# Decode-sample attention cut into four groups, spread over four prompt tiles

**Profile.** How to read it: one execution, slowest core, us unless ns; L and a number is a source line. 1 busy time by engine, 2 the same in 40 slices (tenths; PEclk the granted TensorE clock), 3 DMA queues, 4 the chain that set the end, 5 groups by cost and what they waited for, 6 DMA issues and landing times.

```text
span 1734.6 us, 22786 instructions; the slowest of 8 cores (1726.3 to 1734.6 us)
## 1 busy us (share of the span) xinstructions
PE 1083.4 (62%) x7568; PEld 716.2 (41%) x7655; DVE 685.9 (40%) x1134; ACT 530.1 (31%) x1369; POOL 76.9 (4%) x159
## 2 busy tenths in 40 slices
PE   0310155688646665666777687668767767876795
PEld 0200143356323333443455355445634544544452
DVE  0101334435345555452544346243535533452312
ACT  0200133224225557233234224322322332242211
POOL 2300000000042110000000000000000000000000
PEclk9955587788866665788899888889888888988898
DMA  9999960231342110101532351154126124421452
GB/s 151 149 129 129 123 139 1 85 122 50 103 125 55 54 54 25 49 25 49 196 121 73 110 210 70 53 206 155 50 91 249 49 74 158 149 92 73 169 198 85
DMA packets 54857, 184.17 MB, mean 106 GB/s; under 512 B 12911, under 2 KB 14648, under 8 KB 53992
## 3 DMA queue, kind: packets, MB, share of 16 engines
q1 hardware_dynamic: 43032, 150.72, 25.7%
q0 software_dynamic: 11712, 32.00, 12.6%
HBM read 197.36 MB, written 28.72 MB: 130 GB/s over the span
## 4 chain that ended last, share of the span: by engine, by line
PE 47%; DVE 18%; ACT 11%; issue 10%; another core or an unknown queue 6%; DMA 5%; SPq 1%; DVEq 1%; POOL 1%; ACTq 0%; POOLq 0%
PE ps L1050 10%; PE ps L1018 10%; PE ps L922 6%; PE ps L594 5%; PE ps L646 4%; DVE s_Ssbx L453 4%; DVE s_st L461 3%; ACT s_Pb L492 2%; DMA s_arena<-onehot 2%; PE ps L1031 2%; PE ps L505 2%; ACT s_tmpA L434 2%; PE ps L605 1%; DMA s_arena<-wup_s 1%
## 5 line engine op out<-in xcount | busy, mean ns | idle before, releaser
L1018 PE MATMUL ps<-s_actT,s_arena 128*128 128x256 bf16 x1792 | 259.2, 309 | 69.6 <-DVE s_xr L1095 37.9
L1050 PE MATMUL ps<-s_arena,s_hidr 128*128 128x512 bf16 x944 | 241.4, 393 | 18.1 <-DVE s_hidr L1023 11.5
L1018 PEld LDWEIGHTS ps<-s_actT,s_arena 128*128 128x128 bf16 x1792 | 195.2, 111 | 132.4 <-issue 81.8
L1023 DVE TENSOR_TENSOR s_hidr<-s_rl 128x512 bf16<-128x512 f32 x112 | 77.1, 691 | 246.1 <-ACT s_rl L1022 245.8
L1022 ACT ACTIVATE s_rl<-ps 128x512 f32<-128x512 f32 x112 | 66.8, 596 | 319.5 <-PE ps L1018 317.9
L1050 PEld LDWEIGHTS ps<-s_arena,s_hidr 128*128 128x128 bf16 x1024 | 100.4, 101 | 122.3 <-issue 37.9
L492 ACT ACTIVATE s_Pb<-s_Ssbx,s_st 128x257 bf16<-128x257 f32 x256 | 131.1, 512 | 61.7 <-DVE s_st L464 30.9
L922 PE MATMUL ps<-s_uT,s_diag 128*128 128x256 bf16 x992 | 138.8, 300 | 9.2 <-DVE s_Ssbx L453 9.2
L579 DVE TENSOR_TENSOR s_diag<-s_identb,s_cwcmb 128x3968 bf16<-128x3968 bf16 x32 | 136.5, 4285 | 10.8 <-PE ps L922 10.8
L594 PE MATMUL ps<-s_hT,s_win 128*128 128x256 bf16 (+1 forms) x904 | 114.3, 291 | 35.1 <-DVE s_hT L421 20.4
L646 PE MATMUL ps<-s_wout,s_mixT 128*128 128x512 bf16 x249 | 73.0, 457 | 89.1 <-DVE s_kT L957 79.7
(11 more groups left out here) (146 smaller groups left out, 1081.1 us busy)
## 6 DMA issues: line engine op xcount, KB each, us to landing
s_arena<-wup_s SPq DMA_DIRECT2D x128, 512.0 KB, 4.9
s_arena<-wdn_s SPq DMA_DIRECT2D x128, 512.0 KB, 4.0
s_xr<-xin SPq DMA_DIRECT2D x17, 512.0 KB, 5.0
wup_s<-wup POOLq DMA_DIRECT2D x16, 512.0 KB, 85.8
wdn_s<-wdn POOLq DMA_DIRECT2D x16, 512.0 KB, 90.8
y<-s_xr POOLq DMA_DIRECT2D x16, 512.0 KB, 3.1
s_win<-win POOLq DMA_DIRECT2D x8, 448.0 KB, 16.3
s_wout<-wout POOLq DMA_DIRECT2D x8, 256.0 KB, 32.6
```

What stands on the lines that cost most here:

```text
L1018: ins = e.matmul(bk[:, fc * TT:(fc + 1) * TT], wu[:, kc, fc * 128:(fc + 1) * 128], aT[:, kc, 0:TT], start=(kc == 0), stop=(kc == 7))
L1023: S.op("dve", lambda e, r_=r_, hd=hd: e.tensor_tensor(hd[:, :, 0:TT], r_[:, :, 0:TT], r_[:, :, 0:TT], ALU.mult), reads=[rb_], writes=[hdb])
L1050: ins = e.matmul(acc[b][half][0][:, :], hd[:, fc, b * 128:(b + 1) * 128], wd[:, fc, half * 512:(half + 1) * 512], start=(f == 0), stop=(f ...
```

**Starting point.**

| what | value |
|---|---|
| time, median of 2 runs | 1736.63 us (1736.49 to 1736.77) |
| the profiled execution's own time | 1736.46 us |
| span of its slowest core | 1734.6 us |
| PE busy | 1083.4 us, 62% of the span |
| DVE busy | 685.9 us, 40% |
| ACT busy | 530.1 us, 31% |
| POOL busy | 76.9 us, 4% |
| chain that ended last | PE 47%, DVE 18%, ACT 11%, issue 10% |
| DMA | 184.17 MB, mean 106 GB/s |

**Reference program.**

```python
def finish_layer(x, attn_o, conv_c, ...):
    c = jax.nn.silu(layernorm(conv_c, conv_ln_g, conv_ln_b))
    x = x + jnp.concatenate([attn_o, c], axis=-1) @ w_out
    hid = jnp.square(jax.nn.relu(rmsnorm(x, norm2_g) @ w_up))
    return x + hid @ w_down
...
        q, k, v, u = project_in(xs, norm1_g[l], w_in[l])
        kk = jnp.concatenate([cache_k[l], k], axis=1)       # 128 cached keys and the new one
        vv = jnp.concatenate([cache_v[l], v], axis=1)
        ao = sink_attention(q, kk, vv, dist_s, valid_s, rel_bias, attn_sinks[l])
...
        xs = finish_layer(xs, ao, cc, conv_ln_g[l], conv_ln_b[l], w_out[l], norm2_g[l], w_up[l], w_down[l])
```

**Change tried.** The samples are computed in four groups of four. Group i is recorded between the first FFN chunks of tile 1 + i, 9 steps after each of chunks 0 to 4 and the rest after chunk 5. In all tiles the front phase of the next tile is now recorded as it was in the plain tiles. Each group takes a bank of its own, starts it with a matmul of zeros, and at its end DVE copies or adds it to an SBUF tile `osum`. The last group does the reduction, the scaling (now on DVE, from `osum`), the output projection and the rmsnorm, whose result goes to `jkt` in place of a rotating `hb`. The GpSimd memsets of the sample buffers move ahead of the tile loop.

```diff
-    def sample_gen():
-        NFR = 6
-        kvfr = [T(f"kvfr{i}", [128, 2, 256], BF16) for i in range(NFR)]
...
+    NFR = 6
+    kvfr = [T(f"kvfr{i}", [128, 2, 256], BF16) for i in range(NFR)]
+    for i in range(NFR):
+        S.op("pool", lambda e, i=i: e.memset(kvfr[i][:], 0.0), writes=[bufs[f"kvfr{i}"]])
...
+    osum = T("osum", [128, 512])
+    smt = T("smt", [128, 8])
+    SG = 4
+
+    def sample_group(gi):
+        s_lo, s_hi = gi * SG, (gi + 1) * SG
         obk_, obb_ = nextbank()
-        reserved.add(bank_index(obk_))
...
+        obi = bank_index(obk_)
+        reserved.add(obi)
...
-        for s0 in range(3):
+        for s0 in range(s_lo, min(s_lo + 3, s_hi)):
             prep(s0)
             yield
-        pend = samp_A(0)
-        yield
-        for s in range(NS):
-            if s + 3 < NS:
+        pend = samp_A(s_lo)
+        yield
+        for s in range(s_lo, s_hi):
+            if s + 3 < s_hi:
                 prep(s + 3)
                 yield
-            nxt = samp_A(s + 1) if s + 1 < NS else None
+            nxt = samp_A(s + 1) if s + 1 < s_hi else None
             yield
             yield from samp_B(s, pend)
             pend = nxt
-        reserved.discard(bank_index(obk_))
-        smt = T("smt", [128, 8])
+        if gi == 0:
+            S.op("dve", lambda e: e.tensor_copy(osum[:, :], obk_[:, :]), reads=[obb_], writes=B("osum"))
+        else:
+            S.op("dve", lambda e: e.tensor_tensor(osum[:, :], osum[:, :], obk_[:, :], ALU.add), reads=[obb_] + B("osum"), writes=B("osum"))
+        reserved.discard(obi)
+        yield
+        if s_hi < NS:
+            return
...
-            S.op("act", lambda e, ob=ob, g=g, h=h, col=col: e.activation(ats[:, col:col + 64], ob[:, g * 64:(g + 1) * 64], AF.Copy, scale=smt[:, h:h + 1]),
-                 reads=[obb, bufs["smt"]], writes=[atsb])
+            src = kvh * 256 + g * 64
+            S.op("dve", lambda e, h=h, col=col, src=src: e.tensor_scalar(ats[:, col:col + 64], osum[:, src:src + 64], smt[:, h:h + 1], None, ALU.mult),
+                 reads=B("osum", "smt"), writes=[atsb])
...
-    sgen = sample_gen()
     load_x(0)
     run_all(aphase(0))
     for t in range(NTILE):
...
         nxtA = None
+        sgrp = sample_group(t - SAMPLE_TILE) if SAMPLE_TILE <= t < SAMPLE_TILE + NS // SG else None
         emit_U(0)
         for fg in range(16):
             if fg + 1 < 16:
...
             emit_D(fg)
-            if t == SAMPLE_TILE:
-                if fg == 1:
-                    load_x(t + 1)
-                if fg < 7:
-                    for _ in range(14):
-                        next(sgen, None)
-                elif fg == 7:
-                    run_all(sgen)
-                    nxtA = aphase(t + 1)
-                    next(nxtA, None)
-                elif fg >= 9:
-                    for _ in range(13):
-                        next(nxtA, None)
-                continue
+            if sgrp is not None:
+                if fg < 5:
+                    for _ in range(9):
+                        next(sgrp, None)
+                elif fg == 5:
+                    run_all(sgrp)
             if fg == 1 and not last:
                 load_x(t + 1)
                 nxtA = aphase(t + 1)
```

More of the change, by code:

```diff
@@ L542, in fO2 @@
                             ins = e.matmul(ob[:, c0:c0 + 64], pt[:, i * 2 + half, :], v_ap_fn(half, kvh),
-                                           start=False, stop=(s_ == NS - 1 and half == 1 and (g0 + i) == 3 and kvh == 1))
+                                           start=False, stop=(s_ == out_state["s_last"] and half == 1 and (g0 + i) == 3 and kvh == 1))
                     return ins
@@ L730, in _record @@
     conv_tail(NS, lambda cc: mixsT[:, 4 + cc, 0:NS], bufs["mixsT"])
-    def sample_gen():
-        NFR = 6
-        kvfr = [T(f"kvfr{i}", [128, 2, 256], BF16) for i in range(NFR)]
[L735 to L740, removed]
+    NFR = 6
+    kvfr = [T(f"kvfr{i}", [128, 2, 256], BF16) for i in range(NFR)]
+    for i in range(NFR):
+        S.op("pool", lambda e, i=i: e.memset(kvfr[i][:], 0.0), writes=[bufs[f"kvfr{i}"]])
+    smat = T("smat", [128, NS * 8])
+    S.op("pool", lambda e: e.memset(smat[:], 0.0), writes=B("smat"))
+    NKT = 4
+    kTs = [T(f"kTs{i}", [128, 256], BF16) for i in range(NKT)]
+    zb = T("zb", [128, 512], BF16)
+    S.op("pool", lambda e: e.memset(zb[:], 0.0), writes=B("zb"))
+    osum = T("osum", [128, 512])
[3 more added lines that the diff above has]
+        s_lo, s_hi = gi * SG, (gi + 1) * SG
         obk_, obb_ = nextbank()
-        reserved.add(bank_index(obk_))
-        ostate = {"smat": smat, "smatb": bufs["smat"], "obank": [obk_[:, 0:256], obk_[:, 256:512]], "obankb": [obb_, obb_], "s": 0}
-        zb = T("zb", [128, 512], BF16)
-        S.op("pool", lambda e: e.memset(zb[:], 0.0), writes=B("zb"))
+        obi = bank_index(obk_)
+        reserved.add(obi)
+        ostate = {"smat": smat, "smatb": bufs["smat"], "obank": [obk_[:, 0:256], obk_[:, 256:512]], "obankb": [obb_, obb_], "s": 0,
+                  "s_last": s_hi - 1}
         S.op("pe", lambda e: e.matmul(obk_[:, :], zb[:, 0:128], zb[:, :], start=True, stop=False), reads=B("zb"), writes=[obb_])
@@ L799, in sample_gen @@
             kvh, g = h // 4, h % 4
-            ob = ostate["obank"][kvh]; obb = ostate["obankb"][kvh]
             col = g * 128 + kvh * 64
-            S.op("act", lambda e, ob=ob, g=g, h=h, col=col: e.activation(ats[:, col:col + 64], ob[:, g * 64:(g + 1) * 64], AF.Copy, scale=smt[:, h:h + 1]),
-                 reads=[obb, bufs["smt"]], writes=[atsb])
+            src = kvh * 256 + g * 64
+            S.op("dve", lambda e, h=h, col=col, src=src: e.tensor_scalar(ats[:, col:col + 64], osum[:, src:src + 64], smt[:, h:h + 1], None, ALU.mult),
+                 reads=B("osum", "smt"), writes=[atsb])
         yield
@@ L809, in sample_gen @@
         yield
-        h2s, h2sb = rot("hb", hb, "hb")
-        rmsnorm(xs_t[:, :], NS, B("xs_t"), None, h2s[0:NS, :], h2sb)
-        transpose_to(h2s, NS, 8, lambda: actT2[(NTILE - 1) % 2][:, :, TT:TT + NS], h2sb, bufs[f"actT{(NTILE - 1) % 2}"], "dve", gcm=g2b)
+        rmsnorm(xs_t[:, :], NS, B("xs_t"), None, jkt[0:NS, :], bufs["jkt"])
+        transpose_to(jkt, NS, 8, lambda: actT2[(NTILE - 1) % 2][:, :, TT:TT + NS], bufs["jkt"], bufs[f"actT{(NTILE - 1) % 2}"], "dve", gcm=g2b)
+        yield
     stage(9)
```

**Outcome.** The kernel now needs 2.3% more time.

The kernel after took 1778.64 us (median of 12 runs), the kernel before 1737.47 us (median of 10 runs beside them). The ratio is 1.0226, with a 95% interval of 1.021 to 1.0241: the change costs about 40 us. The profiled execution of the kernel after took 1779.55 us, its slowest core 1777.9 us. In some runs a group of cores got a lower granted clock than the rest and took longer; where that would mislead, I name the median span of the undisturbed cores, those with a mean granted clock of 0.80 or more in any run of a kernel. It is 1769 us for the kernel after, and 1729 and 1731 us for the kernel before in the two sets of runs further down.

A forecast was written before the change was run, and what follows sets the result against it. The in-order sample chain through PE, DVE and ACT was the bound. Four tiles at 55 us plus 12 us make 232 us, less 10 us overlap: 222 against 208 us, plus 14 us, so 1750 us, range 1712 to 1782 us.

The forecast's parts named there:

- The present cost of 208 us: Samples in the kernel before: 200 us of sample stretch hiding eight FFN chunks, and a squeezed front phase behind them.
- 222 us: Net cost of the samples after the change: 232 us less perhaps 10 us for overlap, against 208 us before.
- The bound of the stretch: Sample stretch: the in-order PE chain waiting for DVE and ACT is the bound; the change cuts it in four, not shorter.
- 43 us for the samples: Estimate for each group of four samples, its first scores and last values having no neighbour to overlap.
- The lower clock of the chunks: FFN chunks in a group run at a lower clock, about paid for by weight loads that are then hidden.
- The start of a group, 7 us: Each group's cache loads queue on GpSimd behind the previous tile's output store; transposes wait some 7 us, four times.
- 10 us back from overlap: Overlap of FFN matmuls with DVE and ACT work in the groups returns perhaps 10 us.
- The price of 9.7 us per sample: Cost of one sample in the kernel before, from the 200 us stretch that hides eight chunks of about 5.5 us.
- Tap matrices and rmsnorm among the samples, 5 us per group: The next tile's rmsnorm and two 4.3 us tap matrices fall among the samples, about 5 us exposed per group.
- First scores and last values without a neighbour: At each group's ends nothing overlaps these; counted within the 43 us for each group of four.
- the squeezed front phase of the kernel before: Front phase behind the samples in the kernel before, counted in their 208 us.
- The way to the other side: Faster if FFN chunks fill the sample chain's waits, hiding about 3 us for each of 20 chunks: about 1690 us.

**Why the prediction was right or wrong.**

The forecast was 1750 us, 14 us more than before, most likely within 2%. The measured ratio was 1.0226, about 40 us more. The direction was right and the size was not; the time lies near the upper end of the range (1712 to 1782 us).

**What costs the time.** The main cause is the late cache load at the start of each of the four groups. GpSimd issues a group's loads behind the output store of the tile before, which waits for that tile's last adds and rmsnorm; PE then waits for them, 38.6 us in the kernel after, where one start cost 9.6 and 1.2 us before. With the loads alone moved ahead of that store, the changed kernel took 1735.47 us in its profiled run, a ratio of 1.0008 (0.9946 to 1.0069) to the kernel before. The same move in the kernel before gave 11 to 12 us (0.993), since it starts only once. On the cores with a granted clock of 0.80 or more the move is worth 39 us with four groups and 11 us with one, so some 28 of the 40 us are the starts paid four times instead of once.

The stretch of tiles 1 to 4 shows how the rest divides. The second column is the median over the eight cores of the profiled execution, in windows of 1 us; the third takes four plain tiles of 155 us off.

| kernel | tiles 1 to 4, us | cost of the samples, us |
|---|---|---|
| before | 823 | 203 |
| after | 860 | 240 |
| after, loads early | 821 | 201 |
| before, loads early | 813 | 193 |
| two groups, loads early | 815 | 195 |

**The present cost of 208 us: right.** By the adds that end a tile, the tile with the samples lasts 356 to 360 us and a plain one 155 us. The samples cost 203 to 205 us before. After the change they cost 240 us, 247 us on the slowest core, where I had 222 us.

**The bound of the stretch: right.** The prediction said that the chain of DVE, ACT and PE sets the pace of a sample and that cutting it in four does not shorten it. PE's wait of transposes for banks that DVE frees stayed at 45.9 us (45.6 before). With the loads out of the way a tile with four samples lasts 202 us, 47 us more than a plain one; I had 43 us for the samples and 5 us for the tap matrices and rmsnorm. The fourth lasts 13 us longer still, with the reduction and the output projection in it, for which I had 12 us. The lower clock of the chunks, which I took as paid for, is small too: PE is busy for 566 us in tiles 1 to 4 of the slowest core, 561 us before (some records of either are missing).

**The start of a group, 7 us: the term that was mis-sized most.** PE waited 9.3 to 10.8 us in each tile with samples, 39.9 us in all, and with these waits gone the kernel was 39 us faster; the sum had four times 7, 28 us. The one start in the kernel before had cost 9.6 and 1.2 us, and the prediction gives no reason for taking less. I had the queue order right, and took too little for what loads take among the others of a tile's start: the cache loads landed after 5.0 us in the median, 2.1 us before, when most of them were issued in the middle of a tile. The Trainium skill ("DMA: Bandwidth & Descriptors", section "Anatomy of one DMA — SWDGE (gpsimd) path") fits one such transfer at about 2.0 us and its bytes over 436 GB/s, which for 31 KB is an estimate of 2.1 us. The trace before agrees with it for loads of 28 to 30 KB issued in the middle of the tile (1.9 to 3.1 us), but not for the first two samples (8.2 to 9.1 us); in the trace after loads took up to 7.9 us. There the load shares the DMA engines with weights, input and output; that the sharing is what slows it is argued from the traffic, and no run separates it.

**10 us back from overlap: not borne out.** The price of 9.7 us per sample had been read from a stretch with eight FFN chunks in it, so what they hide was in it already; I subtracted it again. With each group recorded in one piece, no chunk between its samples, the median core took 8 us more than the changed kernel, so all the overlap of chunks with samples is worth at most about that, and only what exceeds the share already in the price could have come back. Without this term the sum for the samples is 204 us beside the loads, where 201 us were measured; with it, 194 us. No run prices the term alone.

**Tap matrices and rmsnorm among the samples, 5 us per group: right in size.** PE waits 5.0 us there in each group. But moving them does not win it back: when the front phase was started after the group instead, that wait went (65.2 to 48.0 us), the transposes behind it waited 24 us more (86.2 to 110.0 us), and the cores with a granted clock of 0.80 or more took 1778 us in the median in place of 1769 us.

**First scores and last values without a neighbour: small.** With the loads out of the way, one group of sixteen took 1724.88 us, two of eight 1725.92 us, and four of four 1735.47 us in its profiled run; the medians of the cores with a granted clock of 0.80 or more are 1720, 1721 and 1730 us. So four groups cost 8 to 10 us more than one, though the squeezed front phase of the kernel before is gone; this term and the tap matrices are both in it. By the sum, four groups would have cost 4 us less than one beside the loads (194 us against 208 less 9.6 us).

**The way to the other side** was that FFN chunks fill the waits of the sample chain, hiding 60 us, and the time is about 1690 us. The runs speak against it: taking every chunk out from between the samples cost 8 us. What stays open is how the last 8 to 10 us divide between the shorter pipelines and the tap matrices within a group. Two groups fewer meet the tap matrices twice less, at 4 to 5 us each, which would be most of it; that was not tried by itself.

**What to carry to other kernels.**

Work cut into pieces pays its start once per piece, so look first at what the first instruction of a piece waits for, in the order of the queue that issues its loads, and not only at the steady state. A load belongs ahead of the store that shares its queue: GpSimd idled 198 us before the store and could have issued the loads in that time; with the loads moved it had issued them 156 us before. A price per unit read from a mixed stretch already holds its overlap; don't subtract it again.

**What the runs showed of the hardware.**

GpSimd-issued loads of 32 KB and less took 2.1 us to land in the median in the kernel before, most of them issued in the middle of a tile (up to 9.1 us for the first samples, at its start), and 5.0 us (1.9 to 7.9 us) in the kernel after, where all are issued at the start of a tile. The traffic in that stretch of the kernel after, 686 to 720 us, in 40 slices: tenths of the DMA engines busy, and GB/s.

```profile
DMA  9588999205901699854699699999520000000000
GB/s 419 231 279 275 390 405 390 106 0 212 390 15 34 178 366 347 303 56 32 84 387 231 205 366 397 389 335 200 84 19 0 19 0 0 0 0 0 0 10 10
```
